# Moving the next group's input stage and the previous group's output stage inside the group loop of an encoder block

## The chip, the cores and the metric

The kernel runs on the 8 cores of one Trainium2 chip. Each core computes one batch element on its own; no data passes between cores. The time is the device time of the slowest core, in microseconds (us). In the text TensorE is PE, VectorE is DVE, ScalarE is ACT, GpSimd is POOL and SyncE is SP, as in the profile.

## The reference

One encoder layer on 4096 tokens of width 1024, for each of 8 batch elements:

```
a = RMSNorm(h)
q, k, v (two kinds of attention), gate_na, gate_dil = split(a @ w_in)
mixed = sigmoid(gate_na) * (y_na @ W_A) + sigmoid(gate_dil) * (y_dil @ W_B)
h = h + mixed @ w_out
c = RMSNorm(h);  h = h + relu(c @ w_up)^2 @ w_down
e = RMSNorm(h);  h = h + sigmoid(e @ w_ple_gate) * (p @ w_ple_proj)
out = RMSNorm(h)
```

`y_na` (neighbourhood attention) and `y_dil` (dilated attention) are finished for all tokens before the part that is changed begins.

## The kernel before

Up to about 1790 us the kernel computes the two attentions. The change does not touch that. The rest, the post stage, runs over 8 groups of 512 tokens. All activations there are kept transposed, features on the partitions and the group's 512 tokens on the free axis: `aTg` (normalised input of a matmul, bf16), `mxT` (the gated mixture, bf16), `hT` (the residual, f32), `uT` (squared ReLU, bf16), `pT` (the layer input `p`, bf16). A group goes through these parts:

- `head_A`: four tiles of 128 tokens. For each, SP loads `x` into `xb` and `p` into `pb`; ACT squares `x` with a sum over the row (L313), takes Ln and Exp of the sum (L316, L319); DVE scales the tile into `an` (L322); PE transposes `an` with eight matmuls (L767) into PSUM bank 7; DVE writes the result into `aTg` (L770); PE transposes `p` (L775) into the same bank, and ACT copies it into `pT` (L778).
- gates: 8 output chunks of 128 features, in two halves of four. Each chunk is 22 matmuls of 512 columns (L816, L823, L830, L837), two sigmoids on ACT, two products on DVE and a sum on POOL into `mxT` (L842). In the first half each chunk is followed by `head_B` for one token tile: SP loads `x` again, into `ost`, PE transposes it in f32 (L791), ACT and DVE copy it into `hT`.
- `w_out` (L856), `w_up` (L874 for the first of eight loads of weights, L880 for the other seven; ReLU on ACT at L886, square on POOL at L888), `w_down` (L897), the gate of the layer input (L915, L921, L930). Behind each residual update `sum_sq` squares `hT` on ACT (L743) and adds it up on PE (L745, bank 6); `rms_finish` (L749, L751, L754) makes the normalised copy from it: the second and third norm into `aTg`, the last one into `hT`.
- the output: PE transposes `hT` back in f32 (L952), ACT and DVE copy each half of a tile into `ost` (L956, L959), SP stores it. There are two `ost` buffers, used in turn by the output and by `head_B`.

The weights of the post stage are 24 loads per group, each a DMA of 128 rows by 4096 numbers from f32 to bf16, issued by POOL into one of four `slot` buffers (`next_slot`, `done_slot`); a buffer is loaded again when its reader has been issued, by whichever point of POOL's queue `done_slot` stands at. Stores and the loads of `x` and `p` are issued by SP. Every engine executes its instructions in the order in which the code writes them, and waits for semaphores in that order (`Sched.op` emits the waits ahead of the instruction). The matmuls take six PSUM banks in turn (`POOLB`).

At the end of a group the order is:

```python
            sum_sq(7, False, True)
            if grp + 1 < 8:
                head_A(grp + 1)
            rms_finish(3, hT, "hT")
            for tt in range(4):
```

and the loop goes on with the output of this group and then with the gates of the next.

Of the kernel before, what the change touches and what calls it, by code (L numbers as in the profile page):

```python
# [245 lines left out]
def build_program(debug=(), stop_after=None):  # L246
# [23 lines left out]
    with ExitStack() as es:  # L270
# [439 lines left out]
        pT = sb(post, "pT", [128, 2, 512], BF16)  # L710
# [47 lines left out]

        def head_A(grp):
            for tt in range(4):  # L760
                t = grp * 4 + tt
                par = t % 2
                norm_transpose((xb, junk, ss, an), t, None, None, 0)
                S.dma("sp", pb[par][:], p_d[t * 128:(t + 1) * 128, :], ("pb", par), writes=[("pb", par)])
                S.op("act", lambda e: e.copy(out=pbb[par][:], in_=pb[par][:]), reads=[("pb", par)], writes=[("pbb", par)])
                for c in range(8):
                    S.op("pe", lambda e: e.transpose(out=ptr_b[:, c * 128:(c + 1) * 128],  # L767
                                                     in_=an[par][:, c * 128:(c + 1) * 128], identity=identb[:]),
                         reads=[("an", par), "identb"], writes=[("ps", 7)], inc=(c == 7))
                S.op("dve", lambda e: e.tensor_tensor(  # L770
                    out=aTg[:, :, tt * 128:(tt + 1) * 128], in0=ptr_b.rearrange("p (c j) -> p c j", c=8),
                    in1=gcols[:, 0:8].unsqueeze(2).broadcast_to([128, 8, 128]), op=ALU.mult),
                    reads=[("ps", 7), "gcols"], writes=[("aTg", c) for c in range(8)])
                for c2 in range(2):
                    S.op("pe", lambda e: e.transpose(out=ptr_b[:, c2 * 128:(c2 + 1) * 128],  # L775
                                                     in_=pbb[par][:, c2 * 128:(c2 + 1) * 128], identity=identb[:]),
                         reads=[("pbb", par), "identb"], writes=[("ps", 7)], inc=(c2 == 1))
                S.op("act", lambda e: e.copy(out=pT[:, :, tt * 128:(tt + 1) * 128],  # L778
                                             in_=ptr_b[:, 0:256].rearrange("p (c j) -> p c j", c=2)),
                     reads=[("ps", 7)], writes=["pT"])  # L780
# [22 lines left out]
        lg = 0  # L803
        head_A(0)
        for grp in range(8):
            tok0 = grp * 512
            for half in range(2):
                sl_na, k_na = next_slot(lg)
                sl_dl, k_dl = next_slot(lg + 1)
                wna = sl_na[:, :].rearrange("p (o k j) -> p o k j", o=4, k=8)  # L810
                wdl = sl_dl[:, :].rearrange("p (o k j) -> p o k j", o=4, k=8)
                for o in range(4):
                    c = half * 4 + o
                    b1, k1 = bank(POOLB)
                    for kc in range(8):
                        S.op("pe", lambda e: e.matmul(b1[:, :], lhsT=wna[:, o, kc, :], rhs=aTg[:, kc, :],  # L816
                                                      start=(kc == 0), stop=(kc == 7)),
                             reads=[k_na, ("aTg", kc)], writes=[k1], inc=(kc == 7))
                    S.op("act", lambda e: e.activation(out=sg[0][:], in_=b1[:, :], func=AF.Sigmoid),
                         reads=[k1], writes=[("sg", 0)])  # L820
                    b2, k2 = bank(POOLB)
                    for kc in range(8):
                        S.op("pe", lambda e: e.matmul(b2[:, :], lhsT=wdl[:, o, kc, :], rhs=aTg[:, kc, :],  # L823
                                                      start=(kc == 0), stop=(kc == 7)),
                             reads=[k_dl, ("aTg", kc)], writes=[k2], inc=(kc == 7))
                    S.op("act", lambda e: e.activation(out=sg[1][:], in_=b2[:, :], func=AF.Sigmoid),
                         reads=[k2], writes=[("sg", 1)])
                    b3, k3 = bank(POOLB)
                    for kc in range(4):
                        S.op("pe", lambda e: e.matmul(b3[:, :], lhsT=wA[:, kc, c * 128:(c + 1) * 128],  # L830
                                                      rhs=y_naT[:, kc, tok0:tok0 + 512], start=(kc == 0), stop=(kc == 3)),
                             reads=["wA"], writes=[k3], inc=(kc == 3))
                    S.op("dve", lambda e: e.tensor_tensor(out=mm_[0][:], in0=b3[:, :], in1=sg[0][:], op=ALU.mult),
                         reads=[k3, ("sg", 0)], writes=[("mm", 0)])
                    b4, k4 = bank(POOLB)
                    for kc in range(2):
                        S.op("pe", lambda e: e.matmul(b4[:, :], lhsT=wB[:, kc, c * 128:(c + 1) * 128],  # L837
                                                      rhs=y_dilT[:, kc, tok0:tok0 + 512], start=(kc == 0), stop=(kc == 1)),
                             reads=["wB"], writes=[k4], inc=(kc == 1))
                    S.op("dve", lambda e: e.tensor_tensor(out=mm_[1][:], in0=b4[:, :], in1=sg[1][:], op=ALU.mult),  # L840
                         reads=[k4, ("sg", 1)], writes=[("mm", 1)])
                    S.op("pool", lambda e: e.tensor_tensor(out=mxT[:, c, :], in0=mm_[0][:], in1=mm_[1][:], op=ALU.add),  # L842
                         reads=[("mm", 0), ("mm", 1)], writes=[("mxT", c)])
                    if half == 0:
                        head_B(grp, o)
                lg += 2
                done_slot()
                done_slot()
            for half in range(2):
                sl, ksl = next_slot(lg)  # L850
                wv_ = sl[:, :].rearrange("p (o k j) -> p o k j", o=4, k=8)
                for o in range(4):
                    c = half * 4 + o
                    b1, k1 = bank(POOLB)
                    for kc in range(8):
                        S.op("pe", lambda e: e.matmul(b1[:, :], lhsT=wv_[:, o, kc, :], rhs=mxT[:, kc, :],  # L856
                                                      start=(kc == 0), stop=(kc == 7)),
                             reads=[ksl, ("mxT", kc)], writes=[k1], inc=(kc == 7))
                    if c > 0:
                        sum_sq(c - 1, c == 1, False)  # L860
                    S.op("dve", lambda e: e.tensor_tensor(out=hT[:, c, :], in0=b1[:, :], in1=hT[:, c, :], op=ALU.add),
                         reads=[k1, ("hT", c)], writes=[("hT", c)])
# [126 lines left out]
```

How the kernel before makes its waits and increments, by code:

```python
    def _emit_waits(self, e, toks):  # L71
        need = {}
        for (sem, val, src) in toks:
            if src == "pe" and e == "pe":
                continue
            k = id(sem)
            if k in self.dsem_by_id:
                val = max(val, self.dsem_by_id[k][1])
            if src in self.csem and sem is self.csem[src]:
                assert val <= self.cnt[src], f"wait on un-incremented op of {src}"
            if self.seen[e].get(k, 0) >= val:
                continue
            if k not in need or need[k][1] < val:
                need[k] = (sem, val)
        for k, (sem, val) in need.items():
            self.eng[e].wait_ge(sem, val)
            self.seen[e][k] = val
            self.n_wait[e] += 1
# [10 lines left out]
    def op(self, e, fn, reads=(), writes=(), inc=True):  # L99
        reads = tuple(reads)
        writes = tuple(writes)
        self._emit_waits(e, self._deps(reads, writes))
        inst = fn(self.eng[e])
        self.n_inst[e] += 1
        if self.cnt[e] >= self.EPOCH and not self.pending[e]:
            self._new_epoch(e)
        if inc:
            inst.then_inc(self.csem[e], 1)
            self.cnt[e] += 1
            tok = (self.csem[e], self.cnt[e], e)
            self.pending[e] = False
# [38 lines left out]
    def finish(self, keys):  # L150
        for k in keys:
            ent = self.dsem[k]
            self.nc.sync.wait_ge(ent[0], ent[1])
        for e, p in self.pending.items():
            assert not p
```

## Time and profile before

| what | value |
|---|---|
| runs | 3911.46 and 3922.74 us, median 3917.1 us |
| profiled execution | 3918.58 us |
| its span on the slowest core (core 4) | 3917.5 us |
| spans of the other cores | 3892.8 to 3914.7 us |
| mean granted TensorE clock | 0.867 to 0.873 |
| busy: PE, DVE, ACT, POOL | 2968.1, 1337.5, 1277.5, 800.6 us |
| chain that ended last, share by engine | PE 60%, ACT 11%, DVE 11%, issue 7%, POOL 5%, DMA 5% |

A row of the timeline gives the start in us, the duration, the engine, the line of the kernel, the operation, what it writes and reads, the count of merged instructions, and in brackets the idle time of the engine just before it with what ended it. A granted clock of 1.00 is 2.4 GHz and 0.50 is 1.2 GHz.

### The profile page before, as it was taken

Reading aid. Unit: us, or ns where it says so; the run is one execution under the profiler, and the core shown is the slowest. Engines: PE = TensorE matmul, PEld = TensorE weight load, DVE = VectorE, ACT = ScalarE, POOL = GpSimd, SP = SyncE. Lnnn points to the kernel's source line nnn. Section 1 sums busy time; section 2 is a strip of 40 time slices with the busy share of each in tenths; the row PEclk is TensorE's granted clock in tenths of the full one; section 3 lists DMA queues with packets and bytes.
Section 4 is the critical chain, followed back from the end, with each engine's and each line's share of the span. In section 5 each row is a group of like instructions: output and inputs, shape, how many; then the busy total and the mean of one; then the engine's idle time right before and its main releaser. Section 6 shows DMA issues by size and latency. Waiting matters only on the chain.

```text
span 3917.5 us, 50155 instructions; the slowest of 8 cores (3892.8 to 3917.5 us)
## 1 busy us (share of the span) xinstructions
PE 2968.1 (76%) x15584; PEld 1455.9 (37%) x15792; DVE 1337.5 (34%) x2168; ACT 1277.5 (33%) x2267; POOL 800.6 (20%) x743
## 2 busy tenths in 40 slices
PE   2068876978577888874986968959869689598697
PEld 1035552655242433422433424424334244243343
DVE  4634552453445456472113123032131230321312
ACT  4203322321445556472313222133132222331322
POOL 1033331334000000000411412314114114132141
PEclk9999886999597888886997978979979889799798
DMA  5100000000010000005764845937738558367473
GB/s 144 50 17 15 15 15 1 15 15 1 1 47 30 24 15 24 16 1 126 131 116 114 150 89 123 158 85 137 126 105 145 106 121 151 94 128 129 99 143 72
DMA packets 58013, 302.91 MB, mean 77 GB/s; under 512 B 6688, under 2 KB 13088, under 8 KB 32288
## 3 DMA queue, kind: packets, MB, share of 16 engines
q0 software_dynamic: 29520, 214.45, 30.6%
q1 hardware_dynamic: 28240, 85.26, 6.6%
q8 instruction: 138, 2.26, 0.2%
q14 instruction: 115, 0.94, 0.1%
HBM read 497.34 MB, written 16.78 MB: 131 GB/s over the span
## 4 chain that ended last, share of the span: by engine, by line
PE 60%; ACT 11%; DVE 11%; issue 7%; POOL 5%; DMA 5%; DVEq 0%; ACTq 0%; SPq 0%; POOLq 0%
PE bank L897 11%; PE bank L880 10%; PE bank L455 4%; PE bank L591 3%; DVE bank L647 3%; PE bank L679 3%; ACT s_PT L532 3%; PE bank L816 3%; PE bank L823 3%; PE bank L856 3%; POOL s_kTz L475 3%; PE bank L487 2%; PE bank L874 2%; PE bank L915 2%; PE bank L921 2%
## 5 line engine op out<-in xcount | busy, mean ns | idle before, releaser
L897 PE MATMUL bank<-s_uT,s_slot 128*128 128x512 bf16 x2016 | 448.2, 379 | 2.1
L455 PE MATMUL bank<-s_aT,s_wmx 128*128 128x512 bf16 x1500 | 342.4, 387 | 134.4 <-DMA s_wmx<-wD 105.7
L880 PE MATMUL bank<-s_aTg,s_slot 128*128 128x512 bf16 x1760 | 386.4, 379 | 1.7
L902 DVE TENSOR_TENSOR s_hT<-bank,s_hT 128x512 f32<-128x512 f32 x64 | 44.3, 692 | 840.6 <-PE bank L897 833.8
L743 ACT ACTIVATE s_sq<-s_hT 128x512 bf16<-128x512 f32 x192 | 120.8, 629 | 633.6 <-DVE s_hT L902 418.7
L647 DVE SCALAR_TENSOR_TENSOR bank<-bank,s_U 128x512 f32<-128x512 f32 (+1 forms) x544 | 294.7, 610 | 67.6 <-PE bank L632 65.8
L651 ACT ACTIVATE s_PT<-bank 128x512 bf16<-128x512 f32 (+1 forms) x544 | 275.8, 535 | 110.6 <-DVE bank L647 80.8
L888 POOL TENSOR_TENSOR s_uT<-s_sg 128x512 bf16<-128x512 f32 x256 | 263.9, 1037 | 223.9 <-ACT s_sg L886 223.5
L897 PEld LDWEIGHTS bank<-s_uT,s_slot 128*128 128x128 bf16 x2048 | 200.2, 98 | 241.9
L455 PEld LDWEIGHTS bank<-s_aT,s_wmx 128*128 128x128 bf16 x1536 | 150.6, 99 | 326.1 <-issue 158.3
L886 ACT ACTIVATE s_sg<-bank 128x512 f32<-128x512 f32 x256 | 152.0, 597 | 324.5 <-PE bank L880 214.7
L880 PEld LDWEIGHTS bank<-s_aTg,s_slot 128*128 128x128 bf16 x1792 | 175.2, 98 | 211.6
L656 PE MATMUL bank<-s_PT,s_vv 128*65 128x512 bf16 (+1 forms) x544 | 194.5, 360 | 67.5 <-ACT s_PT L651 59.0
L126 POOL DMA_DIRECT2D s_slot<-wS x192 | 106.7, 556 | 497.3 <-PE bank L745 407.8
L842 POOL TENSOR_TENSOR s_mxT<-s_mm 128x512 bf16<-128x512 f32 x64 | 80.8, 1263 | 605.2 <-DVE s_mm L840 605.2
L527 DVE SCALAR_TENSOR_TENSOR bank<-bank,s_dmask 128x512 f32<-128x512 f32 x288 | 179.9, 690 | 64.2 <-PE bank L510 63.0
L532 ACT ACTIVATE s_PT<-bank 128x512 bf16<-128x512 f32 x288 | 164.3, 606 | 74.0 <-PE bank L510 47.9
L632 PE MATMUL bank<-s_qT,s_kTz 128*128 128x512 bf16 (+1 forms) x528 | 185.8, 362 | 0.0
L490 ACT CAST s_vv<-bank 128x512 bf16<-128x512 f32 x48 | 28.2, 588 | 462.5 <-PE bank L487 454.9
L544 PE MATMUL bank<-s_PT,s_vv 128*65 128x128 bf16 x984 | 112.8, 255 | 83.0 <-ACT s_PT L532 78.4
L745 PE MATMUL bank<-s_sq,s_onesb 128*128 128x512 bf16 x184 | 77.7, 422 | 121.2 <-ACT s_sq L743 120.6
L460 DVE TENSOR_TENSOR s_t<-bank,s_Ctab 128x512 f32<-128x512 f32 x96 | 66.4, 692 | 296.4 <-POOL s_kTz L475 117.7
(128 smaller groups left out, 4077.1 us busy)
## 6 DMA issues: line engine op xcount, KB each, us to landing
s_slot<-wS POOLq DMA_DIRECT2D x192, 1024.0 KB, 9.8
s_xb<-x SPq DMA_DIRECT2D x32, 512.0 KB, 3.8
s_pxb<-x SPq DMA_DIRECT2D x32, 512.0 KB, 5.5
s_ost<-x SPq DMA_DIRECT2D x32, 512.0 KB, 4.3
out<-s_ost SPq DMA_DIRECT2D x32, 512.0 KB, 2.8
s_U<-rpbx SPq DMA_DIRECT2D x8, 1408.0 KB, 6.1
s_wmx<-wD POOLq DMA_DIRECT2D x6, 1280.0 KB, 10.7
s_ppb<-p SPq DMA_DIRECT2D x32, 128.0 KB, 5.4
```

The source lines that it names most:

```text
L455: S.op("pe", lambda e: e.matmul(bk[:, :], lhsT=wv[:, kc, off:off + 128], rhs=aT[:, kc, nsl], start=(kc == 0), stop=(kc == 7)), reads=["wmx ...
L527: S.op("dve", lambda e: e.scalar_tensor_tensor(out=bsc[:, :].rearrange("p (a f) -> p a f", a=4), in0=bsc[:, :].rearrange("p (a f) -> p a f ...
L532: S.op("act", lambda e: e.activation(out=PT[pt_i][:], in_=bsc[:, :], func=AF.Exp), reads=[ksc], writes=[("PT", pt_i)])
L632: S.op("pe", lambda e: e.matmul(bsc[:, 0:n], lhsT=kTz[hi][:, j * 128:(j + 1) * 128], rhs=qT[:, 64 * R:64 * R + n], start=True, stop=True), ...
L647: S.op("dve", lambda e: e.scalar_tensor_tensor(out=bsc[:, 0:n], in0=bsc[:, 0:n], scalar=0.125, in1=Uh[:, tsel, m0 * 64:(m0 + nr) * 64], op ...
L651: S.op("act", lambda e: e.activation(out=PT[pt_i][:, 0:n], in_=bsc[:, 0:n], func=AF.Exp), reads=[ksc], writes=[("PT", pt_i)])
L656: S.op("pe", lambda e: e.matmul(banks[ob][0:65, 0:n], lhsT=vv[:, j, hi, 0:65], rhs=PT[pt_i][:, 0:n], start=first, stop=last), reads=vkeys ...
L743: S.op("act", lambda e: e.activation(out=sq[c % 2][:], in_=hT[:, c, :], func=AF.Square), reads=[("hT", c)], writes=[("sq", c % 2)])
L880: S.op("pe", lambda e: e.matmul(bks[o][0][:, :], lhsT=wv_[:, o, kc, :], rhs=aTg[:, kc, :], start=(kc == 0), stop=(kc == 7)), reads=[ksl, ( ...
L886: S.op("act", lambda e: e.activation(out=sg[ri][:], in_=bks[o][0][:, :], func=AF.Relu), reads=[bks[o][1]], writes=[("sg", ri)])
L888: S.op("pool", lambda e: e.tensor_tensor(out=uT[:, fc, :], in0=sg[ri][:], in1=sg[ri][:], op=ALU.mult), reads=[("sg", ri)], writes=[("uT", ...
L897: S.op("pe", lambda e: e.matmul(b1[:, :], lhsT=wv_[:, kc, :], rhs=uT[:, kc, :], start=(kc == 0), stop=(kc == 31)), reads=[ksl, ("uT", kc)] ...
```

## The change

The post stage is written in another order, with one more buffer:

- `head_A` of the next group is cut into four calls of `head_A_tile`, one behind each second load of `w_up` (i = 1, 3, 5, 7). Since it writes `aTg` there, the second and third norm and what reads them (`w_up`, the gate of the layer input) use `mxT` in place of `aTg`, and `pT` has two buffers.
- `rms_finish(3)` directly follows the last `sum_sq`.
- The output of a group is a function, `output_stage`, and is called in the next group between the two halves of the gates. `head_B` moves from the first half of the gates to the second.

```diff
-        pT = sb(post, "pT", [128, 2, 512], BF16)
+        pT = [sb(post, f"pT{i}", [128, 2, 512], BF16) for i in range(2)]
...
+        def head_A_tile(grp, tt):
+            t = grp * 4 + tt
+            par = t % 2
+            pTg = pT[grp % 2]
+            norm_transpose((xb, junk, ss, an), t, None, None, 0)
...
         def head_A(grp):
             for tt in range(4):
...
+                head_A_tile(grp, tt)
...
+            gates_half(grp, 0, False)
+            if grp > 0:
+                output_stage(grp - 1)
+            gates_half(grp, 1, True)
...
-            rms_finish(1, aTg, "aTg")
+            rms_finish(1, mxT, "mxT")
...
+                if grp + 1 < 8 and i % 2 == 1:
+                    head_A_tile(grp + 1, i // 2)
...
-            rms_finish(2, aTg, "aTg")
+            rms_finish(2, mxT, "mxT")
...
             sum_sq(7, False, True)
-            if grp + 1 < 8:
-                head_A(grp + 1)
             rms_finish(3, hT, "hT")
...
+        output_stage(7)
```

On ACT, in the `w_up` stage of a group. Before, from the norm to the gate of the layer input (L886 is the ReLU):

```order
L749 ACTIVATE s_rbc<-bank,s_cst 128x512
L751 ACTIVATE s_rbc<-s_rbc 128x512
L886 ACTIVATE s_sg<-bank 128x512 x32
L743 ACTIVATE s_sq<-s_hT 128x512 x8
L749 ACTIVATE s_rbc<-bank,s_cst 128x512
```

The 32 ReLUs stood together.

On ACT, the same place now (L919 is the ReLU, L313 the square of the next group's first tile):

```order
L751 ACTIVATE s_rbc<-s_rbc 128x512
L919 ACTIVATE s_sg<-bank 128x512 x8
L313 ACTIVATE s_pjunk,s_pss<-s_pxb 128x1024
L316 ACTIVATE s_pss<-s_pss,s_cst 128x1
L319 ACTIVATE s_pss<-s_pss 128x1
L765 CAST s_ppbb<-s_ppb 128x256
L778 COPY s_pT<-bank 128x2x128
L919 ACTIVATE s_sg<-bank 128x512 x8
```

The five instructions of a tile stand behind the eighth ReLU and ahead of the ninth; on PE the tile's ten transposes stand at the same place among the matmuls of `w_up`.

On PE, from the end of a group into the gates of the next. Before (last tile of `head_A`, then the output, then the first chunk of the gates and `head_B`):

```order
L767 MATMUL bank<-s_identb,s_pan 128x128 x8
L775 MATMUL bank<-s_identb,s_ppbb 128x128 x2
L952 MATMUL bank<-s_identf,s_hT 128x128 x32
L816 MATMUL bank<-s_aTg,s_slot 128x512 x8
L823 MATMUL bank<-s_aTg,s_slot 128x512 x8
L830 MATMUL bank<-s_y_naT,s_wA 128x512 x4
L837 MATMUL bank<-s_y_dilT,s_wB 128x512 x2
L791 MATMUL bank<-s_identf,s_ost 128x128 x8
```

The output's 32 transposes (L952) stood ahead of all gates.

On PE, the same stretch now, from the fourth chunk of the gates (L820 to L841) over the output (L862) to the first tile of `head_B` (L795):

```order
L820 MATMUL bank<-s_aTg,s_slot 128x512 x8
L827 MATMUL bank<-s_aTg,s_slot 128x512 x8
L834 MATMUL bank<-s_y_naT,s_wA 128x512 x4
L841 MATMUL bank<-s_y_dilT,s_wB 128x512 x2
L862 MATMUL bank<-s_identf,s_hT 128x128 x32
L820 MATMUL bank<-s_aTg,s_slot 128x512 x8
L827 MATMUL bank<-s_aTg,s_slot 128x512 x8
L834 MATMUL bank<-s_y_naT,s_wA 128x512 x4
L841 MATMUL bank<-s_y_dilT,s_wB 128x512 x2
L795 MATMUL bank<-s_identf,s_ost 128x128 x8
```

Four chunks of gates now stand between the last `sum_sq` and the output; between the output and `head_B` there is one chunk, as before. The order of the DMAs on SP and on POOL is the same as before, each queue taken by itself.

## Rows read from the trace of the kernel before

**Rows 1.** Timeline of PE, from the end of one group into the next.

```profile
2322.24 0.58 PE L745 MATMUL bank<-s_sq,s_onesb 128*128 128x512 bf16 x1 [1.33 <-ACT s_sq L743]
...
2332.26 1.01 PE L767 MATMUL bank<-s_identb,s_pan 128*128 128x128 bf16 x8 [3.30 <-DVE s_pan L322]
2334.82 0.37 PE L775 MATMUL bank<-s_identb,s_ppbb 128*128 128x128 bf16 x2 [1.55 <-DVE s_aTg L770]
...
2347.29 0.37 PE L775 MATMUL bank<-s_identb,s_ppbb 128*128 128x128 bf16 x2 [1.55 <-DVE s_aTg L770]
...
2359.50 1.67 PE L816 MATMUL bank<-s_aTg,s_slot 128*128 128x512 bf16 x7
...
2369.12 1.94 PE L791 MATMUL bank<-s_identf,s_ost 128*128 128x128 f32 x8 [4.93 <-DMA s_ost<-x]
2370.85 3.62 PE L816 MATMUL bank<-s_aTg,s_slot 128*128 128x512 bf16 x8
...
2378.59 1.89 PE L816 MATMUL bank<-s_aTg,s_slot 128*128 128x512 bf16 x8
...
2383.34 1.04 PE L791 MATMUL bank<-s_identf,s_ost 128*128 128x128 f32 x8
...
2389.84 1.89 PE L816 MATMUL bank<-s_aTg,s_slot 128*128 128x512 bf16 x8
...
2408.83 1.67 PE L856 MATMUL bank<-s_mxT,s_slot 128*128 128x512 bf16 x7
2411.77 2.10 PE L856 MATMUL bank<-s_mxT,s_slot 128*128 128x512 bf16 x9 [1.27 <-POOL s_mxT L842]
```

**Rows 2.** Timeline of ACT, the same stretch and the `w_up` stage behind it.

```profile
2329.32 1.06 ACT L313 ACTIVATE s_pjunk<-s_pxb 128x1024 bf16<-128x1024 f32 x1
...
2362.30 0.59 ACT L956 COPY s_ost<-bank 128x512 f32<-128x512 f32 x1 [2.44 <-DMA out<-s_ost]
...
2380.69 0.60 ACT L819 ACTIVATE s_sg<-bank 128x512 f32<-128x512 f32 x1 [1.64 <-PE bank L816]
...
2455.19 0.60 ACT L886 ACTIVATE s_sg<-bank 128x512 f32<-128x512 f32 x1 [1.13 <-PE bank L880]
```

**Rows 3.** Timeline of PE, start of `w_up` in the group before.

```profile
2165.91 9.23 PE L874 MATMUL bank<-s_aTg,s_slot 128*128 128x512 bf16 x31 [3.79 <-DVE s_aTg L754]
2174.98 48.51 PE L880 MATMUL bank<-s_aTg,s_slot 128*128 128x512 bf16 x220
```

**Rows 4.** Windows: stretch, length, busy by engine, granted clock, DMA share, GB/s.

```profile
2168.00:2170.00 2.00, 2.00 (x6) 0.73 (x5) 2.00 (x4) 0.00 (x0) 0.00 (x0) 0.50 1.07 225
...
2336.00:2338.00 2.00, 0.00 (x0) 0.00 (x0) 0.51 (x1) 1.61 (x5) 0.00 (x0) 0.50 0.00 0
...
2358.00:2360.00 2.00, 1.95 (x16) 1.63 (x16) 0.79 (x2) 0.58 (x1) 0.00 (x0) 0.99 0.78 311
```

**Rows 5.** Timeline of SP and POOL: stores, second loads of x, weight loads.

```profile
2356.48 6.95 SPq L126 DMA_DIRECT2D out<-s_ost  x4
2363.53 15.64 SPq L126 DMA_DIRECT2D s_ost<-x  x4
...
2391.71 1.10 POOL L126 DMA_DIRECT2D s_slot<-wS  x2
```

**Rows 6.** Timeline of SP at the start of the post stage.

```profile
1798.19 0.33 SPq L126 DMA_DIRECT2D s_pxb<-x  x1
...
1808.30 0.33 SPq L126 DMA_DIRECT2D s_pxb<-x  x1
```

**Rows 7.** DMA issues at 1798, 1808 and 2391 us, and the page's stores: KB, us to landing.

```profile
s_pxb<-x SPq DMA_DIRECT2D x1, 512.0 KB, 16.5
...
s_pxb<-x SPq DMA_DIRECT2D x1, 512.0 KB, 20.0
...
s_slot<-wS POOLq DMA_DIRECT2D x2, 1024.0 KB, 11.3
...
out<-s_ost SPq DMA_DIRECT2D x32, 512.0 KB, 2.8
```

More of the change, by code:

```diff
@@ L759, in head_A @@
         def head_A(grp):
             for tt in range(4):
[L761 to L777, printed above, removed]
@@ L801, in head_B, with gates_half @@
                          reads=[kxb], writes=[("hT", 4 + c4) for c4 in range(4)])
[L803 to L805 removed]
+        lgc = {"n": 0}
+        def gates_half(grp, half, with_head_b):
             tok0 = grp * 512
[L807 to L862, printed above, removed]
[L863 to L944 removed]
@@ new lines, in gates_half @@
+            lg = lgc["n"]
+            sl_na, k_na = next_slot(lg)
+            sl_dl, k_dl = next_slot(lg + 1)
+            wna = sl_na[:, :].rearrange("p (o k j) -> p o k j", o=4, k=8)
+            wdl = sl_dl[:, :].rearrange("p (o k j) -> p o k j", o=4, k=8)
+            for o in range(4):
+                c = half * 4 + o
+                b1, k1 = bank(POOLB)
+                for kc in range(8):
+                    S.op("pe", lambda e: e.matmul(b1[:, :], lhsT=wna[:, o, kc, :], rhs=aTg[:, kc, :],
+                                                  start=(kc == 0), stop=(kc == 7)),
+                         reads=[k_na, ("aTg", kc)], writes=[k1], inc=(kc == 7))
+                S.op("act", lambda e: e.activation(out=sg[0][:], in_=b1[:, :], func=AF.Sigmoid),
+                     reads=[k1], writes=[("sg", 0)])
+                b2, k2 = bank(POOLB)
+                for kc in range(8):
+                    S.op("pe", lambda e: e.matmul(b2[:, :], lhsT=wdl[:, o, kc, :], rhs=aTg[:, kc, :],
+                                                  start=(kc == 0), stop=(kc == 7)),
+                         reads=[k_dl, ("aTg", kc)], writes=[k2], inc=(kc == 7))
+                S.op("act", lambda e: e.activation(out=sg[1][:], in_=b2[:, :], func=AF.Sigmoid),
+                     reads=[k2], writes=[("sg", 1)])
+                b3, k3 = bank(POOLB)
+                for kc in range(4):
+                    S.op("pe", lambda e: e.matmul(b3[:, :], lhsT=wA[:, kc, c * 128:(c + 1) * 128],
+                                                  rhs=y_naT[:, kc, tok0:tok0 + 512], start=(kc == 0), stop=(kc == 3)),
+                         reads=["wA"], writes=[k3], inc=(kc == 3))
+                S.op("dve", lambda e: e.tensor_tensor(out=mm_[0][:], in0=b3[:, :], in1=sg[0][:], op=ALU.mult),
+                     reads=[k3, ("sg", 0)], writes=[("mm", 0)])
+                b4, k4 = bank(POOLB)
+                for kc in range(2):
+                    S.op("pe", lambda e: e.matmul(b4[:, :], lhsT=wB[:, kc, c * 128:(c + 1) * 128],
+                                                  rhs=y_dilT[:, kc, tok0:tok0 + 512], start=(kc == 0), stop=(kc == 1)),
+                         reads=["wB"], writes=[k4], inc=(kc == 1))
+                S.op("dve", lambda e: e.tensor_tensor(out=mm_[1][:], in0=b4[:, :], in1=sg[1][:], op=ALU.mult),
+                     reads=[k4, ("sg", 1)], writes=[("mm", 1)])
+                S.op("pool", lambda e: e.tensor_tensor(out=mxT[:, c, :], in0=mm_[0][:], in1=mm_[1][:], op=ALU.add),
+                     reads=[("mm", 0), ("mm", 1)], writes=[("mxT", c)])
+                if with_head_b:
+                    head_B(grp, o)
@@ L945, in build_program, with output_stage @@
+            lgc["n"] += 2
+            done_slot()
+            done_slot()
+        def output_stage(grp):
             for tt in range(4):
```

193 lines of the change are left out of this document (113 added, 80 removed).

## The prediction

> **What bounds the kernel now.** I read the cores first (all within 0.7%, so one core stands for all), then the page's table of waits, then the timeline of PE over one group boundary, with ACT, SP and POOL beside it. The post stage is bound by PE executing its queue in order: where it waits, nothing else is late. The reader is to see three things. First, the boundary between two groups: the last `sum_sq` matmul ends at 2322.82, the last transposes of `head_A` at 2347.66, the gates of the next group start at 2359.50, and `w_out` starts at 2408.83 [rows 1]. So `head_A` takes 24.8 us of PE's queue, four cycles of about 6.2 us in which PE waits 3.3 us for the normalised tile and 1.5 us for the copy out of bank 7. Second, the first tile of `head_B` waits 4.9 us for the second load of `x` [rows 1], which SP can only issue at 2363.53, when the stores before it have freed `ost` [rows 5]. Third, the clock: within `head_A` it is granted at 0.50 [rows 4], and after a wait of 3.8 us at the start of `w_up` 31 matmuls took 9.2 us, where the stream behind them needs 0.216 us each (48.5 us for 224, four of which lack a record), 6.7 us for 31 [rows 3].
>
> **The change part by part.** All sums are for one boundary, against the profiled execution's 3918.6 us, which lies 1.5 us above the median; seven boundaries have the change, and the first group's `head_A` and the last group's output stay as they were.
>
> *`head_A` into `w_up`.* A tile's square on ACT now stands behind the ReLU of the chunk that PE has just finished, and PE's transposes stand ahead of the next load's matmuls. ACT can't start the tile before PE ends, and PE can't go on before the tile is done: the move puts the cycle into the stream, it doesn't put it beside the stream. Its length: 0.2 us from the last matmul to ACT (chunk of gates done at 2380.48, sigmoid at 2380.69), 0.6 us for the ReLU [rows 1, 2]; from the start of the square to the first transpose 2.94 us (2329.32 to 2332.26), from there to the end of the transposes of `p` 2.93 us (2335.19) [rows 1, 2]. That is 6.7 us, less 0.1 us by which the next matmul overlaps the end of the last: 6.6 us, against 6.2 us for a cycle before. The loads of `x` and `p` cost nothing: two tiles are loaded during the gates, the other two have two loads' time of `w_up` each. If that cover were gone, PE would wait for the rest of a landing.
>
> Then the clock. PE has worked 1.4 us in these 6.6 us, and in the same pattern of work within `head_A` the clock was at 0.50. The stream of `w_up` that follows starts at half clock. What that costs is bounded by two restarts: 1.7 us (3.62 us for eight matmuls in place of 1.89) and 2.5 us (9.2 less 6.7) [rows 1, 3]; with the transposes at half speed as well (1.94 in place of 1.04) and a slow second chunk the first becomes about 3.0. I take 2.25 us. A tile costs 8.85 us, four cost 35.4 us, and 24.8 us go: plus 10.6 us.
>
> *Gates ahead of the output.* Without `head_A` and output the boundary starts with four chunks of gates, 19.0 us (2389.84 to 2408.83 in rows 1), with `aTg` ready and its weights loaded long before. PE comes to it at half clock, since the end of the layer input's gate is full of waits; before, the output's transposes had restored the clock (0.99 at 2358) [rows 4]. That is another 2.25 us, so the output starts 21.25 us behind the last `sum_sq`. The Ln, Exp and eight products of the last norm now lie beside these gates and cost nothing: the six banks carry PE into the third chunk before it needs a product from DVE. If the banks ran out earlier, the part of the norm still to do would come back as a wait.
>
> *From the output to `head_B`.* PE needs 3.5 us for 32 transposes at full clock (0.9 us for eight, 2383.34 to the next chunk) and 4.75 us for the chunk behind them, but the end is set by the DMAs: first store 1.9 us after the first transpose, second at 2.7 (estimates, from 0.11 us per transpose and 0.6 us per copy [rows 1, 2]); the buffers come free with the landing, the copies of tiles 2 and 3 follow, then stores 2 and 3, then the second load of `x`. Before, the second store's landing let ACT go on at 2362.30, the load of `x` was issued at 2363.53 and PE went on at 2369.12, 5.6 us later [rows 1, 2, 5]. With a quicker start and the same landings the new chain is 13.3 us from the output's first transpose to `head_B`.
>
> But what now runs beside it? At the end of the first half of the gates POOL issues two weight loads, 2.6 us behind the last matmul [rows 5]; before, they fell into a stretch without stores, and now they fall on the stores: two loads keep the DMA engines busy until about 15 us after the output's start (their landings average 11.3 us) [rows 7]. How SP's transfers fare under weight loads the trace shows once, at the start of the post stage: two loads of `x` issued at 1798.19 and 1808.30 landed 16.5 and 20.0 us later [rows 6, 7], at 1814.7 and 1828.3. One small load of `p` lies between them in SP's queue, so in 13.6 us two transfers went through, 6.8 us each, a small one as slow as a large one; a store landed in 2.8 us as the median [rows 7]. With 6.6 us per transfer from 2.9 us on, the stores land about 9 and 15.5 us after the output's start; the copies of tile 3 take 0.8 us, stores 2 and 3 and the load of `x` are issued by 17.4 us, when store 2 has landed, and PE goes on at 22.9 us in place of 13.3. The bounds are 20 us (POOL late, first store through before the collision) and 25 us (stores slower than loads); between them 22.9 is what the only measured rate gives.
>
> The Trainium skill states another share (DMA: Bandwidth & Descriptors, SWDGE vs HWDGE vs iDMA): the engine takes its queues in turn, packet by packet, with packets of preferably at most 4 KB. With packets of one size SP would get half, not a fifth or less as in rows 6 and 7; the sum by that is a rival below.
>
> *From `head_B` to `w_out`.* Before, 39.7 us (2369.12 to 2408.83); now without the four chunks that went ahead, 20.7 us, and 0.9 us less because the last tile of `head_B` covers most of the wait of 1.27 us for `mxT` [rows 1].
>
> *Sum.* Before, 86.0 us from the last `sum_sq` to `w_out`, of which 61.2 without `head_A`. Now 21.25 + 22.9 + 20.7 - 0.9 = 64.0: plus 2.8. With `head_A`, 10.6 + 2.8 = 13.4 us more per boundary, times seven 94 us: **4012 us**. The bounds of clock (1.7 to 3.0 us, five restarts) and of the DMA chain (20 to 25 us) give 8 to 19 us per boundary, so 3974 to 4053.
>
> **The rivals.**
>
> *The stores don't collide* (the not-slower side). If the two weight loads leave the stores alone, the chain is 13.3 us, 9.6 us shorter, and 3.8 us per boundary remain: 3945 us, within the noise. For it: the first store starts just ahead of the weight loads. Against it: the second starts behind, and rows 6 and 7. It decides at about 20.6 us from output to `head_B`: below that the kernel is less than 2% slower.
>
> *Equal shares.* A store of 512 KB moves in 1.7 us alone (311 GB/s at 2358, rows 4), in 3.4 us at half the rate. The stores land at 6.3 and 9.7 us, the load of `x` is issued at 13.2 and lands 7.2 us later, still in company: 20.4 us, 2.5 less than mine, 3994 us. This is what the skill's sentence on packets gives here.
>
> *The clock holds in `w_up`.* Then four restarts of 2.25 us go, 9.0 us per boundary: 3949 us. Against it: the 3.8 us wait of rows 3 was no longer than the first wait of a tile, and its matmuls ran at 0.50 [rows 4].
>
> *The tiles hide, as the order is meant.* If ACT had finished a tile before PE came to it, each tile would cost PE its 1.4 us of transposes, 5.6 in place of 35.4: minus 16.4 us per boundary, 3804 us. The order on ACT speaks against it: the square stands behind the eighth ReLU.
>
> **How the numbers follow.** 58% for my forecast, 14% for no collision, 10% for equal shares, 7% for the clock that holds, 6% for hidden tiles, 5% for something slower than 4050. The range from 3938 to 4045 leaves out the hidden tiles, about half of the two cases near 3947, and the tail above: some 17%. Two per cent, about what a measurement of this kernel can tell from no change, is 78 us, so slower begins at 3996: four fifths of my forecast, a good third of equal shares and the tail give 0.55. Faster is the hidden tiles alone, 0.06; the rest, 0.39, is the same.
>
> **What would show it.** In `w_up` PE should wait some 3.7 us for `an` four times per group and 1.5 us for bank 7, and the eight matmuls behind should take about 3.4 us; `head_A` then makes some 35 us of a group. The output should start about 21 us after the last `sum_sq`, and PE should wait for `ost` some 12 to 14 us ahead of the first `head_B`, with landings of the stores of 6 us and more. Landings of 3 us mean no collision. If the tiles' waits are shorter than 1 us, or the clock stays at 1.00 through them, the first term is wrong; if PE waits for gates, banks or weights anywhere else in the group, I have missed a wait.

## The result: 2.7% slower

The ratio of the changed kernel to the kernel before is 1.0271 [1.0233, 1.0309]. The medians are 4022.4 us (10 executions) and 3918.6 us (7), 104 us apart. Executions in which the granted clock of a whole die was lower are left out of these and of every figure below. The profiled executions are 4018.94 and 3918.58 us, with spans of 4017.9 and 3917.5 us: 100.4 us apart.

The first row of the page is that of the kernel, the others are from its parts on busy time and on DMA issues (KB each, median us to landing):

```profile
span 4017.9 us, 50044 instructions; the slowest of 8 cores (3992.5 to 4017.9 us)
## 1 busy us (share of the span) xinstructions
PE 3021.3 (75%) x15792; PEld 1456.9 (36%) x15792; DVE 1335.8 (33%) x2168; ACT 1276.8 (32%) x2267; POOL 800.9 (20%) x743
...
out<-s_ost SPq DMA_DIRECT2D x32, 512.0 KB, 5.4
```

DVE, ACT and POOL are as busy as before. PE's busy time can't be set against the 2968.1 us before as it stands, since 208 of its matmul records are missing there (15584 of 15792). From 1795 us on, in the post stage, it is 1744.7 us against 1696.0 (with 144 of 7680 records missing). The stores' median went from 2.8 us [rows 7] to 5.4.

The table of PE's waits in the post stage of the changed kernel (engine and line, what it waited for: us, times, longest) tells more. All its rows add to 466.8 us, those of before to 411.3: 55 of the 100 us are waits, and the other 45 are the same work done more slowly, in the main at a lower clock, as the rows below show. Its longest rows:

```profile
PE bank L767 <- DVE s_pan L322: 123.2, 31, 10.0
PE bank L745 <- ACT s_sq L743: 120.2, 70, 3.6
PE bank L795 <- DMA s_ost<-x: 113.2, 8, 16.3
PE bank L775 <- DVE s_aTg L770: 46.2, 30, 1.9
```

Rows of the same table before (L952 is the output, L791 `head_B`):

```profile
PE bank L767 <- DVE s_pan L322: 115.8, 31, 9.0
PE bank L952 <- DVE s_hT L754: 35.2, 64, 3.8
PE bank L791 <- DMA s_ost<-x: 22.2, 7, 4.9
```

PE waits for a normalised tile (L767) and for the copy out of bank 7 (L775) as long as it did before, 115.8 and 45.9 us there. Moving the tiles took away no wait for a tile. One wait did go: the output waits 5.3 us for the last norm, 35.2 before, since gates now stand ahead of it. The wait of `head_B` for the second load of `x` grew from 22.2 us to 113.2.

Where the time lies follows from the starts of `w_up`. From the first to the eighth they are 1933.40 us apart (1909.37 to 3842.77), before 1841.75 (1901.83 to 3743.58): 13.1 us more for each of seven groups, 91.7 in all. The first `w_up` starts 7.5 us later, and what follows the eighth takes 1.2 us longer. That is the whole 100.4.

The timeline of PE in the changed kernel, over the second period (L889 is `w_out`, L907 and L913 `w_up`, L932 `w_down`, L820 and the three lines behind it the gates, L862 the output, L795 `head_B`):

```profile
2184.61 9.94 PE L907 MATMUL bank<-s_mxT,s_slot 128*128 128x512 bf16 x32 [3.79 <-DVE s_mxT L754]
2194.39 7.07 PE L913 MATMUL bank<-s_mxT,s_slot 128*128 128x512 bf16 x32
2204.99 1.01 PE L767 MATMUL bank<-s_identb,s_pan 128*128 128x128 bf16 x8 [3.53 <-DVE s_pan L322]
2207.48 0.37 PE L775 MATMUL bank<-s_identb,s_ppbb 128*128 128x128 bf16 x2 [1.48 <-DVE s_aTg L770]
2207.64 15.61 PE L913 MATMUL bank<-s_mxT,s_slot 128*128 128x512 bf16 x64
...
2273.71 16.68 PE L932 MATMUL bank<-s_uT,s_slot 128*128 128x512 bf16 x64
...
2375.22 0.59 PE L745 MATMUL bank<-s_sq,s_onesb 128*128 128x512 bf16 x1 [0.98 <-ACT s_sq L743]
2375.60 3.17 PE L820 MATMUL bank<-s_aTg,s_slot 128*128 128x512 bf16 x8
...
2395.88 3.66 PE L862 MATMUL bank<-s_identf,s_hT 128*128 128x128 f32 x32
...
2420.72 1.94 PE L795 MATMUL bank<-s_identf,s_ost 128*128 128x128 f32 x8 [16.31 <-DMA s_ost<-x]
...
2441.07 1.67 PE L889 MATMUL bank<-s_mxT,s_slot 128*128 128x512 bf16 x7
```

A tile costs the stream twice. PE waits 3.53 and 1.48 us, and the 64 matmuls behind it take 15.61 us where the same number takes 14 at full clock (7.07 us for 32). This second part, a stream that begins at half clock, is called a restart below. The windows of the changed kernel behind the first tile (busy time of each engine, then granted clock, DMA share, GB/s) show the second part:

```profile
2207.00:2209.00 2.00, 1.52 (x6) 0.73 (x7) 0.33 (x1) 0.37 (x1) 0.00 (x0) 0.50 0.96 213
2209.00:2211.00 2.00, 2.00 (x6) 0.69 (x5) 0.00 (x0) 0.00 (x0) 0.00 (x0) 0.51 0.98 242
2211.00:2213.00 2.00, 2.00 (x11) 0.93 (x10) 0.00 (x0) 0.60 (x1) 0.87 (x1) 1.00 0.97 272
```

At 0.50 and 0.51 six matmuls fit into 2 us, at 1.00 eleven, with the same weights and PE busy throughout. Before, the stream of seven loads ran unbroken [rows 3].

At this boundary, 24.8 us pass from the output's transposes (2395.88) to `head_B` (2420.72), 16.31 of them waiting; over the seven boundaries it is 23.2 to 24.8, mean 24.0. What PE waits for is seen in the chain that ended last, at the first boundary of the changed kernel (start, us, what):

```profile
2119.42 0.45 PE bank L862 x4
...
2121.27 2.88 DMA out<-s_ost
...
2125.01 13.07 DMA out<-s_ost
2138.15 4.86 DMA s_ost<-x
...
2143.24 1.94 PE bank L795 x8
```

A store, its landing, the next store through the same buffer, its landing, the load of `x`: two stores and a load in a row. The four stores of this boundary landed in 2.9, 4.3, 13.1 and 14.5 us; the second and the fourth by their DMA issues, in the windows 2121.7 to 2123 and 2126 to 2128.5 (KB, us to landing):

```profile
out<-s_ost SPq DMA_DIRECT2D x1, 512.0 KB, 4.3
...
out<-s_ost SPq DMA_DIRECT2D x1, 512.0 KB, 14.5
```

POOL issues the two weight loads at 2121.95, and they are what the late stores meet. The DMA view of the changed kernel over this stretch, 2121.7 to 2143.3 (queue: packets, MB, share of 16 engines' time):

```profile
q0 software_dynamic: 288, 2.10, 58.8%
q1 hardware_dynamic: 747, 2.73, 35.7%
```

POOL's queue (q0) and SP's (q1) together fill 94.5% of it, and the load of `x` for `head_B` lands at its end. How they divide it is seen in two shorter windows, 2126 to 2128.5 and 2135 to 2139:

```profile
q0 software_dynamic: 35, 0.29, 94.3%
...
q0 software_dynamic: 86, 0.68, 81.6%
q1 hardware_dynamic: 93, 0.32, 21.0%
```

In the first only POOL's packets pass, though the third store was issued at 2125.01. Later the two queues pass about the same number of packets (from 2130 to 2139 us 186 and 194), and as POOL's hold twice the bytes, SP gets a third of them.

### The profile page after: what moved, and what is told of

It reads as the page before. It is cut to its first block, busy times and chain, and to the rows that moved or that the text cites. A ratio compares the mean times of both kernels' runs of the same rounds, so it can differ in the third digit from the quotient of the medians.

```text
span 4017.9 us, 50044 instructions; the slowest of 8 cores (3992.5 to 4017.9 us)
## 1 busy us (share of the span) xinstructions
PE 3021.3 (75%) x15792; PEld 1456.9 (36%) x15792; DVE 1335.8 (33%) x2168; ACT 1276.8 (32%) x2267; POOL 800.9 (20%) x743
## 4 chain that ended last, share of the span: by engine, by line
PE 60%; ACT 11%; DVE 10%; DMA 7%; issue 7%; POOL 5%; DVEq 0%; ACTq 0%; SPq 0%; POOLq 0%
PE bank L932 11%; PE bank L913 11%; PE bank L455 4%; DMA out<-s_ost 3%; PE bank L591 3%; DVE bank L647 3%; PE bank L820 3%; ACT s_PT L532 3%; PE bank L679 3%; PE bank L827 2%; PE bank L889 2%; POOL s_kTz L475 2%; PE bank L487 2%; PE bank L956 2%; PE bank L907 2%
## 5 line engine op out<-in xcount | busy, mean ns | idle before, releaser
L932 PE MATMUL bank<-s_uT,s_slot 128*128 128x512 bf16 x2048 | 465.2, 387 | 0.0
L913 PE MATMUL bank<-s_mxT,s_slot 128*128 128x512 bf16 x1792 | 436.5, 409 | 0.0
L932 PEld LDWEIGHTS bank<-s_uT,s_slot 128*128 128x128 bf16 x2048 | 203.8, 100 | 250.8 <-issue 17.9
L913 PEld LDWEIGHTS bank<-s_mxT,s_slot 128*128 128x128 bf16 x1792 | 185.9, 104 | 240.6 <-issue 59.1
L919 ACT ACTIVATE s_sg<-bank 128x512 f32<-128x512 f32 x256 | 152.0, 597 | 372.0 <-PE bank L913 262.8
L322 DVE TENSOR_SCALAR s_pan<-s_pxb,s_pss 128x1024 bf16<-128x1024 f32 x32 | 24.1, 753 | 530.0 <-ACT s_pss L319 530.0
```

The costliest lines, as they stand in the source:

```text
L913: S.op("pe", lambda e: e.matmul(bks[o][0][:, :], lhsT=wv_[:, o, kc, :], rhs=mxT[:, kc, :], start=(kc == 0), stop=(kc == 7)), reads=[ksl, ( ...
L919: S.op("act", lambda e: e.activation(out=sg[ri][:], in_=bks[o][0][:, :], func=AF.Relu), reads=[bks[o][1]], writes=[("sg", ri)])
L932: S.op("pe", lambda e: e.matmul(b1[:, :], lhsT=wv_[:, kc, :], rhs=uT[:, kc, :], start=(kc == 0), stop=(kc == 31)), reads=[ksl, ("uT", kc)] ...
```

## The experiments

Two theories stood at the start. One takes the loss in two parts: the tiles stand in PE's queue with a restart at half clock, and the stores and the load of `x` share the DMA engines with two weight loads. Its rivals put it all on one of them, on something else in the new order, or explain the slow stores by turns that queues take row by row. All diffs are against the changed kernel unless the text says otherwise. Each ratio is to executions of the kernel before from the same set of runs; its medians there were 3921.2, 3918.4 and 3922.7 us.

**`head_A` back in its old place, output and `head_B` as changed.**

```
-                if grp + 1 < 8 and i % 2 == 1:
-                    head_A_tile(grp + 1, i // 2)
...
             sum_sq(7, False, True)
+            if grp + 1 < 8:
+                head_A(grp + 1)
             rms_finish(3, hT, "hT")
```

> The changed kernel with the four input tiles of the next group put back between the last sum_sq and the last norm; output and head_B stay where the change put them. If the loss is made of two parts, tiles in the w_up stream (about 8.3 us each there against 6.2 at the boundary, so 8 to 10 us per group) and the stores that meet the weight loads, this takes the first away: 56 to 75 us less than the changed kernel, about 3955, a ratio to before of 1.007 to 1.013. If the tiles cost the same in either place and the whole loss is at the output, the ratio stays at 1.027.

Measured: 1.0078 [1.0031, 1.0126], median 3957.3 us. That is as expected: 36 us above the kernel before (3921.2 us in this set; the interval allows 12 to 49), 5 per boundary; the other 65 us of the change belong to the tiles in `w_up`.

**Output and `head_B` back, tiles in `w_up` as changed.**

```
-            gates_half(grp, 0, False)
-            if grp > 0:
-                output_stage(grp - 1)
-            gates_half(grp, 1, True)
+            gates_half(grp, 0, True)
+            gates_half(grp, 1, False)
...
             rms_finish(3, hT, "hT")
-        output_stage(7)
+            output_stage(grp)
```

> The changed kernel with the output put back ahead of the gates of the next group and head_B back in the first half; the input tiles stay in w_up. Two-part theory: the collision is gone, the tiles' loss stays, and the norm's table load is back on the path: 8 to 11 us per group over before, 60 to 80 us, a ratio of 1.015 to 1.020. If the whole loss is at the output, the ratio is 1.000 or below (the tiles cost nothing more); if it is all in the tiles, it stays at 1.027.

Measured: 1.0121 [1.0033, 1.0209], median 3977.5 us, 56 us above (the interval allows 13 to 82). The interval holds what was expected, and the median lies just under it. 36 and 56 make 92 of the 101 us by which the changed kernel lies above the same 3921.2, so the two parts add up about as separate costs do, as far as intervals this wide can tell. In its table of waits the one for `x` is back where it was:

```profile
PE bank L795 <- DMA s_ost<-x: 20.1, 7, 4.1
```

**Both weight loads of the first half of the gates issued later, behind the second chunk of the second half.**

```
                     head_B(grp, o)
+                    if o == 1:
+                        done_slot()
+                        done_slot()
             lgc["n"] += 2
-            done_slot()
-            done_slot()
+            if with_head_b:
+                done_slot()
+                done_slot()
```

> The changed kernel, with one edit: the two weight loads that POOL issues at the end of the first half of the gates are issued behind the second chunk of the second half, after the stores. If they hold the stores back, stores land in about 3 us, the time from the output's first transpose to head_B falls from 24 to between 13 and 15 us, and the kernel gains 60 to 75 us: about 3950, a ratio to before of 1.006 to 1.012. If the chain of stores and loads through two buffers is long by itself, the 24 us stay, and so does the ratio of 1.027.

Measured: 1.0129 [1.0008, 1.0251]; two executions, 3979.2 and 3983.9 us. Timeline of PE in this kernel at the first boundary (L866 is the output, L893 `w_out`):

```profile
2121.07 3.66 PE L866 MATMUL bank<-s_identf,s_hT 128*128 128x128 f32 x32
...
2133.03 1.07 PE L795 MATMUL bank<-s_identf,s_ost 128*128 128x128 f32 x8 [3.56 <-DMA s_ost<-x]
...
2156.97 5.86 PE L893 MATMUL bank<-s_mxT,s_slot 128*128 128x512 bf16 x16 [4.32 <-DMA s_slot<-wS]
```

Without the weight loads beside them the stores land in 3.1 us as the median, and `head_B` comes 12.0 us behind the output here, 12.0 to 15.8 over the seven boundaries, mean 14.5, in place of 24.0. That is the collision, shown by taking it away. But of these 9.5 us per boundary only 6 arrive, and of the expected 60 to 75 us some 41: `w_out` now waits for its weights, 4.3 us here and 24.8 over the run, and its 16 matmuls start at half clock (5.86 us, where eight take 1.89 at full clock). The wait moved from one reader to another.

**Only the second weight load later, behind the first chunk of the second half.**

```
+                    if o == 0:
+                        done_slot()
             lgc["n"] += 2
             done_slot()
-            done_slot()
+            if with_head_b:
+                done_slot()
```

> The changed kernel with only the second of the two weight loads put behind the first chunk of the second half of the gates; the first is issued where the change has it, beside the stores. If stores and the load of x wait because the DMA engines are busy with the weights, the wait goes with the amount: one load's work less, about 6 us, from output to head_B 17 to 19 us in place of 24, and stores 2 and 3 land in 6 to 8 us; 35 to 45 us less than the changed kernel, a ratio to before of 1.015 to 1.019. If one load beside the stores is as bad as two (the queues are shared in a way in which any weight load stops the stores until it is through), 22 us or more stay.

Measured: 4017.7 and 4021.9 us, no gain; two executions give no interval. Over the seven boundaries `head_B` came 21.2 to 28.7 us behind the output, mean 25.0: the expected 17 to 19 us were missed, and the rival's 22 or more was met on average. But the edit did less than was meant. POOL doesn't wait for `head_B`, and at four boundaries it issued the second load 11.0 to 13.0 us behind the output's start, ahead of the load of `x` (17.0 to 18.8); these are the four with 25.6 to 28.7 us. At the other three it came at 19.5 to 19.9, behind the load of `x`, and `head_B` after 21.2 to 22.7. At the first boundary, one of these, the stores landed in 4.4, 12.7, 9.5 and 2.8 us: one load beside them still held up two. Over the whole run the wait for `x` is as long as in the changed kernel:

```profile
PE bank L795 <- DMA s_ost<-x: 117.9, 9, 19.2
```

**PE kept busy while it waits for a tile**: 14 matmuls ahead of each tile's transposes.

```
                 if grp + 1 < 8 and i % 2 == 1:
+                    for _ in range(14):
+                        S.op("pe", lambda e: e.matmul(banks[6][:, :], lhsT=identb[:, :], rhs=mxT[:, 0, :],
+                                                      start=True, stop=True),
+                             reads=["identb", ("mxT", 0)], writes=[("ps", 6)])
                     head_A_tile(grp + 1, i // 2)
```

> The changed kernel with 14 matmuls of 512 columns more in front of each tile's transposes in w_up, into the bank that sum_sq does not use at that point; their result is used by nothing. They fill some 3.0 of the 3.5 us in which PE waits for the tile. If the stream behind a tile is slow because the clock fell in the wait, the granted clock stays at 1.00 and 64 matmuls take 13.9 us again in place of 15.5 to 16.7: 45 to 65 us less than the changed kernel, a ratio to before of 1.011 to 1.016. If they are slow for another reason (weights late, memory ports), nothing changes: 1.027.

Measured: 1.0112 [1.0073, 1.0152], median 3970.8 us: 52 us faster than the changed kernel by giving PE more to do. Timeline of PE in this kernel, three tiles of one group (L927 the added matmuls, L936 `w_down`):

```profile
2196.85 15.66 PE L913 MATMUL bank<-s_mxT,s_slot 128*128 128x512 bf16 x64
2212.34 3.19 PE L927 MATMUL bank<-s_mxT,s_identb 128*128 128x512 bf16 x14
2216.03 0.61 PE L767 MATMUL bank<-s_identb,s_pan 128*128 128x128 bf16 x8 [0.51 <-DVE s_pan L322]
2218.54 0.27 PE L775 MATMUL bank<-s_identb,s_ppbb 128*128 128x128 bf16 x2 [1.90 <-DVE s_aTg L770]
2218.66 13.97 PE L913 MATMUL bank<-s_mxT,s_slot 128*128 128x512 bf16 x64
...
2238.49 15.53 PE L913 MATMUL bank<-s_mxT,s_slot 128*128 128x512 bf16 x64
...
2259.96 13.97 PE L936 MATMUL bank<-s_uT,s_slot 128*128 128x512 bf16 x64
```

Two of four streams now run their 64 matmuls in 13.97 us, without a restart (the granted clock is 1.00 from 2218 to 2222); two still take 15.5 to 15.7 (0.50 from 2198 to 2200). Over the seven groups 18 of 28 have no restart. The added matmuls take up the time that was a wait (0.51 us of 3.53 are left), so they can't have gained there; the matmuls of `w_up` and `w_down` were busy for 404.6 and 454.1 us, 436.5 and 465.2 in the changed kernel, and these 43 us are most of the gain. So the clock is a cost of its own beside the waits.

**Each weight load as two DMAs with rows half as long; and, apart from it, each store as two with rows half as long.**

```
+            for hf in range(2):
+                nc.gpsimd.dma_start(out=slots[s][:, hf * 2048:(hf + 1) * 2048],
+                                    in_=wS_d[l_glob % N_LOADS][:, hf * 2048:(hf + 1) * 2048]).then_inc(ent[0], 16)
```

> The changed kernel with each weight load of the post stage issued as two DMAs of half the columns, so that a row of one is 8 KB of f32 and not 16 KB; the bytes are the same. In the changed kernel stores 2 and 3 took some 13 us to land beside two weight loads, where 0 and 1 took 2.9 and 4.3. If the DMA engines take the two queues' rows in turn, a store waits for half as many bytes with each of its rows: stores 2 and 3 land in 8 to 9 us, head_B starts 4 to 5 us earlier and the kernel gains 25 to 35 us, a ratio to before of 1.018 to 1.021. If a store gets its share by bytes, or waits for the whole of what was queued ahead, nothing changes: 1.027, or a little more for POOL's 192 extra issues.

```
+                for hf in range(2):
+                    S.dma("sp", out_d[t * 128:(t + 1) * 128, hf * 512:(hf + 1) * 512],
+                          ost[par][:, hf * 512:(hf + 1) * 512], ("out", par), reads=[("ost", par, hf)])
```

> The changed kernel with each store of a tile issued as two of half the columns, so that a row of one is 2 KB and not 4 KB and SP's queue has twice as many rows for the same bytes. If the DMA engines take SP's and POOL's rows in turn, stores 2 and 3 need twice as many turns: they land in 18 us or more, head_B starts 3 to 8 us later, and the ratio to before is 1.032 to 1.042. If the share goes by bytes, landings and ratio stay where they are, 13 us and 1.027.

Measured: 1.0236 [1.0216, 1.0257] for the weights, 1.0265 [1.0247, 1.0283] for the stores; both expectations by turns were missed, and the ratio for the weights lies between what its two theories gave. With half weight rows the last two stores landed in 10.5 and 12.0 us rather than 13.1 and 14.5, but the load of `x` took 7.4 rather than 4.9, and `head_B` came 23.6 us behind the output as the mean of seven boundaries, 24.0 in the changed kernel. With half store rows, twice as many turns for the same bytes, `head_B` came after 26.0 us as the mean, and the kernel is no slower than the changed one.

The packets tell more than the times. In the kernel with half store rows, from 2125 to 2129 us (queue: packets, MB, share of 16 engines' time):

```profile
q0 software_dynamic: 95, 0.66, 86.0%
q1 hardware_dynamic: 95, 0.17, 12.3%
```

From 2122 to 2133 us it is 237 packets of POOL and 238 of SP, with 1.81 and 0.45 MB. With half weight rows it is 298 and 277 from 2118 to 2126 us, with 1.08 and 1.01 MB. So while both queues have packets under way they take turns packet by packet, whatever a packet holds, and a share by bytes falls. What the sum for the half store rows left out is that the turns end with the weights' packets: from 2134 to 2136 us the stores' half rows passed at 193 a microsecond, where it had been some 22. Row length moved bytes from one queue to the other and single landings, but the end of the stretch by no more than 2 us. The Trainium skill (DMA: Bandwidth & Descriptors, SWDGE vs HWDGE vs iDMA) has the engine go round its queues, changing over only at packet boundaries; the trace agrees, with 237 packets against 238. The first microseconds, in which POOL's packets pass alone, don't follow from it.

**The part of a tile on ACT and DVE written one load of weights ahead of its transposes.**

```
-                if grp + 1 < 8 and i % 2 == 1:
-                    head_A_tile(grp + 1, i // 2)
+                if grp + 1 < 8:
+                    if i % 2 == 0:
+                        head_A_prep(grp + 1, i // 2)
+                    else:
+                        head_A_tile(grp + 1, i // 2)
```

`head_A_prep` holds the loads, the norm up to `an` and the cast of `p`; `head_A_tile` keeps the transposes and the copies behind them.

> The changed kernel with ACT's and DVE's part of a tile (square, Ln, Exp, scaling, copy of p) written one load of w_up earlier than its transposes: behind i = 0, 2, 4, 6, the transposes behind i = 1, 3, 5, 7 as in the change. If the tiles cost what they do because ACT's part stands between the last ReLU and PE's transposes, PE no longer waits 3.5 us for a tile, only 1.5 us for bank 7, the clock stays up, and a tile costs 2.9 us in place of 8.3: 28 times 5.4 is 150 us less than the changed kernel, about 3870, a ratio to before of 0.985 to 0.992. If ACT or DVE is late anyway (tile's input or an engine busy), less than half of that comes.

Measured: 0.9848 [0.9798, 0.9898], median 3852.3 us of three executions (3850.8 to 3871.4), 170 us under the changed kernel from the same instructions; 150 were expected. Timeline of PE in this kernel at one tile (L771 and L779 the transposes, L918 `w_up`):

```profile
2185.49 0.61 PE L771 MATMUL bank<-s_identb,s_pan 128*128 128x128 bf16 x8
2188.00 0.27 PE L779 MATMUL bank<-s_identb,s_ppbb 128*128 128x128 bf16 x2 [1.90 <-DVE s_aTg L774]
2188.13 13.97 PE L918 MATMUL bank<-s_mxT,s_slot 128*128 128x512 bf16 x63
```

No wait for the tile, transposes at full clock, no restart, though the wait of 1.90 us for bank 7 is still there. A tile costs the stream 2.6 us (2185.49 to 2188.13). This settles the first part of the theory.

**The same, with both weight loads issued behind the first chunk of the second half.** Against the kernel above:

```
                     head_B(grp, o)
+                    if o == 0:
+                        done_slot()
+                        done_slot()
             lgc["n"] += 2
-            done_slot()
-            done_slot()
+            if with_head_b:
+                done_slot()
+                done_slot()
```

> The edit of the run with the early tiles, and the two weight loads issued behind the first chunk of the second half of the gates (one chunk earlier than in the run with the later loads, where w_out then waited 4.3 us for its weights). Two-part theory: the gains add, 150 us and some 10 us per group, about 3800, a ratio to before of 0.967 to 0.976. If the weights come late again, 0.975 to 0.985.

Measured: 0.9705 [0.9682, 0.9727], median 3801.3 us. One chunk earlier than in the experiment on later loads, the weights reach `w_out` without a wait in the table, and the wait for `x` falls from 108.5 to 52.8 us. `head_B` comes 12.4 to 15.4 us behind the output.

**In addition, `p`'s transposes in one of the six matmul banks in place of bank 7, and the second load of `x` into the `xb` buffers in place of `ost`, the first two of them issued ahead of the gates.**

```
+        def load_B(grp, tt):
+            S.dma("sp", xb[par][:], x_d[t * 128:(t + 1) * 128, :], ("x", par), writes=[("xt", par)])
...
+            load_B(grp, 0)
+            load_B(grp, 1)
             gates_half(grp, 0, False)
```

> As the run before, and two edits more: the transposes of p go to one of the six banks in turn in place of bank 7, so that PE doesn't wait for DVE's copy; and head_B's x is loaded into the two xb buffers, which are idle then, ahead of the stores, so that head_B waits for no store. A tile then costs PE 1.3 us (28 times 7 us less than in the changed kernel, 196 us), and from output to head_B PE needs 8.3 us in place of 24 with no restart at half clock behind (some 17 us per boundary, 119 us): about 3710, a ratio to before of 0.94 to 0.955. If the stores, still through two buffers, hold ACT and DVE back and with them the gates' banks, 0.955 to 0.97.

Measured: 0.9454 [0.9432, 0.9475], median 3704.2 us: 5.5% faster than the kernel before and the fastest of all. Timeline of PE in this kernel (L878 the output, L805 `head_B`):

```profile
2317.88 3.66 PE L878 MATMUL bank<-s_identf,s_hT 128*128 128x128 f32 x32
...
2326.12 1.04 PE L805 MATMUL bank<-s_identf,s_pxb 128*128 128x128 f32 x8
```

`head_B` follows the output in 8.2 us at all seven boundaries, all of it work: the load no longer stands behind the stores for its buffer, and it is issued ahead of them. The wait for `x` is 18.6 us over the run. What each of the edits made here together brought of the 97 us is not shown. The largest wait left in the post stage is that of `sum_sq` for its square, 121.9 us, which the change doesn't touch.

## Why the prediction was right, and where it was not

**Tiles in `w_up`: right.** Forecast 8.85 us a tile, 35.4 for four. From the first matmul of `w_up` to the first of `w_down` 89.1 us pass (2184.61 to 2273.71), 57.4 before, from 2165.91 in [rows 3] to this row:

```profile
2223.32 21.10 PE L897 MATMUL bank<-s_uT,s_slot 128*128 128x512 bf16 x95
```

That is 31.7 more. The restart behind the fourth tile falls into `w_down`, 16.68 us where 13.97 is full clock: 2.7 more. Together 34.4, 8.6 a tile; over the seven groups it is about 8.2. PE's wait was 3.53 us (3.7 forecast), the restarts 1.5 to 2.7 us (2.25 taken).

**Gates ahead of the output: right.** 20.1 us from the end of the last `sum_sq` to the output (2375.81 to 2395.88) against 21.25.

**Output to `head_B`: the sum was right, the way to it was not.** 22.9 forecast, 24.0 measured. The step that failed is the sharing of the DMA engines: "With 6.6 us per transfer from 2.9 us on, the stores land about 9 and 15.5 us after the output's start". The first two stores landed undisturbed or nearly, in 2.9 and 4.3 us, which is about 5 and 7 us after the output's start, and the collision fell on the third and fourth with 13.1 and 14.5 us. A rate taken from two loads of `x` at the start of the post stage was no rule for stores. That the sum came out is luck: the first two stores were faster than forecast and the third slower. What the runs show in its place is that POOL's packets pass alone for some 4 us (57 of them against 4 of SP's from 2125.3 to 2129.3) and that the queues then take turns packet by packet. The load of `x` is issued at 2138.15, when the weights are nearly through: none of their packets passes after 2141. Why POOL's queue passes alone at first, and why one weight load beside the stores still left 21.2 to 22.7 us, stays open.

**From `head_B` to `w_out`: right.** 20.4 us (2420.72 to 2441.07) against 19.8.

**Per boundary** 13.1 us against 13.4, and seven of them 91.7 against 94. The rest of the 100.4, 8.7 us, was not in the sum. The first `w_up` is 7.5 us later: 2.0 us of it were there before the gates began (last transposes of `p` at 1837.33, before 1835.37), and 5.6 come from the first group's `head_B`, which the prediction had left as it was. It too now stands in the second half of the gates, where the weight loads meet its third tile:

```profile
1879.00 1.15 PE L795 MATMUL bank<-s_identf,s_ost 128*128 128x128 f32 x8 [3.97 <-DMA s_ost<-x]
1879.94 3.54 PE L820 MATMUL bank<-s_aTg,s_slot 128*128 128x512 bf16 x8
```

3.97 us of wait and 1.65 of restart (3.54 in place of 1.89); before, that group's `head_B` had no wait.

**The rivals.** No collision: against it the 13.1 and 14.5 us and the 14.5 us to `head_B`, as the mean, without the loads. Equal shares gave 20.4 us to `head_B`; no boundary was below 23.2. Its turns by packets are what the trace shows; its sum took both queues' packets as equal, where 186 of POOL held 1.37 MB and 194 of SP 0.73, and had no stretch in which POOL's pass alone. A clock that holds: 0.50 behind the tile. Hidden tiles: no wait for a tile went, but the run with the work on ACT and DVE written earlier shows that it was possible, and its 3852 us with the boundary's loss still in it is what the order could have given.

## What to carry to other kernels

A chain that ends on PE, moved into a dense stream of matmuls, cost that stream 2.6 us a tile when its parts on other engines were written one weight load ahead of its matmuls; written at the same place, it brought its latency along and a clock restart with it, 8.2 us a tile (3852 us against 4022 for the same instructions). When stores move, look at which large transfers are issued in the same 20 us and which buffer the next load waits for: a buffer that the stores don't hold and an issue ahead of them brought the load's wait from 52.8 to 18.6 us over the run, where reshaping transfers left it above 100. Postponing a transfer can be paid by its reader, so look there before counting the gain, and look in the trace whether it was postponed at every boundary.

## What the runs showed of the hardware

- A store of 512 KB that lands in 2.9 us alone took 13.1 and 14.5 us beside two weight loads of 1 MB each in bf16, read as f32. Halving the rows of the loads gave 10.5 and 12.0 us, halving those of the stores about 15, and the end of the stretch came 0.4 us sooner and 2.0 later.
- While weight loads from POOL and stores from SP were both under way, the two queues passed equal numbers of packets, not equal bytes: 237 and 238 packets with 1.81 and 0.45 MB in 11 us, 298 and 277 with 1.08 and 1.01 MB in 8 us. When the weight loads began, POOL's packets first passed alone, for some 4 us in the changed kernel.
- PE's clock behind a gap of 6 us with some 1.4 us of work in it cost 1.5 to 2.7 us. With 3.2 us of matmuls added into the same gap the restart went at 18 of 28 tiles and stayed at 10, within one group at two and two. What separates them no run here shows.
